# Two transformer blocks on one core: the convolved input projections with held weights, 512-column matmuls and four PSUM banks

### What does this kernel compute?

```python
u = rmsnorm(h, mix_pre_g)
z, xbc, dt_raw, q, k, v, gate_logits = split(u @ w_in)
xbc = silu(causal_dwconv(xbc, conv_w, conv_b))     # 4 taps along the rows, 3072 channels
dt  = softplus(dt_raw + dt_bias)
y   = ssd_chunked(x, dt, -exp(a_log), B, C)        # x, B, C: 2048, 512, 512 channels of xbc
y   = rmsnorm((y + d_skip * x) * silu(z)) * norm_g @ w_branch
```

### What does the change do?

Each 128-channel half of an x unit gets a bank of its own. Its eight held weight blocks of WH move XTH and XTL together (512 columns) and its eight of WL move XTH (256 columns) into the bank's second half. ScalarE copies that second half out (`x_low_part`), VectorE adds it to the first (`x_sum`) at the head of the item, and the taps read the sum in SBUF. Transposes and copies of pairs of units stand together at the odd units. The running sums go to bank 7, ahead of the seventh x unit.

```diff
+        XLOW, XSUM = XDEC, T1
+        def x_bank(n, f):
+            return ((0, 4) if n < 4 else (0, 2))[n % 2] + f
 # ScalarE
+            def x_low_part(n, f):
+                act.wait_ge(w_used, U_XZ + X_AT[n] + 1) if f else act.wait_ge(x_block, n + 1)
+                if n:
+                    act.wait_ge(x_sums, 2 * n + f - 1)
+                nc.scalar.activation(XLOW[:, f * TOK:(f + 1) * TOK], PS[x_bank(n, f)][:, TOK:2 * TOK],
+                                     ACT.Copy).then_inc(x_low, 1)
...
-                    act.wait_ge(w_used, c + 1)
+                    x_low_part(n, 0)
+                    x_low_part(n, 1)
+                    act.wait_ge(x_sums, 2 * n + 2)
...
-                                                   PS[n % 2][:, f * TOK:(f + 1) * TOK], ACT.Identity,
+                                                   XSUM[:, f * TOK:(f + 1) * TOK], ACT.Identity,
 # VectorE
+            def x_sum(n, f):
+                dve.wait_ge(x_low, 2 * n + f + 1)
+                if n:
+                    dve.wait_ge(conv_done, n)
+                tt(XSUM[:, f * TOK:(f + 1) * TOK], PS[x_bank(n, f)][:, 0:TOK], XLOW[:, f * TOK:(f + 1) * TOK],
+                   ALU.add).then_inc(x_sums, 1)
...
+                    if n == 6:
+                        dve.wait_ge(cums, 1)
+                        own.inc(nc.vector.tensor_copy(CUM, PS[7][:, 0:64]))
+                        nc.vector.tensor_copy(EX_ROW, PS[7][:, 0:128]).then_inc(cum_cols, 1)
+                    x_sum(n, 0)
+                    x_sum(n, 1)
                     dve.wait_ge(conv_1, n + 1)
...
-                            ins = stt(dst, PS[n % 2][:, f * TOK:(f + 1) * TOK - back], COLS[:, j:j + 1], dst,
+                            ins = stt(dst, XSUM[:, f * TOK:(f + 1) * TOK - back], COLS[:, j:j + 1], dst,
...
-                    if 1 <= n <= 8:
-                        x_keep(n - 1)
+                    if 1 <= n <= 9 and n % 2:
+                        if n > 1:
+                            x_keep(n - 2)
+                        if n < 9:
+                            x_keep(n - 1)
 # TensorE
+            def held_block(c, b, bank):
+                blocks = [slice(k * 256 + b * P, k * 256 + (b + 1) * P) for k in range(KD)]
+                for k, ws in enumerate(blocks):
+                    mm(PS[bank], WH[:, slot(c), ws], XT[:, k, :, :].rearrange("p u t -> p (u t)"), start=k == 0,
+                       stop=False)
+                for k, ws in enumerate(blocks):
+                    ins = mm(PS[bank][:, TOK:2 * TOK], WL[:, slot(c), ws], XTH[:, k, :], start=False, stop=k == KD - 1)
+                return ins
...
-                    if n > 1:
-                        pe.wait_ge(conv_done, n - 1)
-                    channels(c, n % 2, None if n else turn_step_sizes)
-                    if n == 2:
-                        pe.wait_ge(dt_raw, 1)
-                    if 1 <= n <= 8:
+                    if n == 6:
+                        pe.wait_ge(a_ok, 1)
+                        pe.wait_ge(x_kept, 4)
+                        # the running sums, into bank 7 (were after unit 5, into bank 3)
...
+                    pe.wait_ge(w_lo, c + 1)
+                    for f in range(2):
+                        if f and n == 0:
+                            turn_step_sizes()
+                        if f and n % 2 and 3 <= n <= 9:
+                            turn_x(n - 2)
+                        if n in (1, 5):
+                            pe.wait_ge(z_kept, 2 if n == 1 else 4)
+                        if n > 1:
+                            pe.wait_ge(x_sums, 2 * (n - 2) + f + 1)
+                        held_block(c, f, x_bank(n, f)).then_inc(w_used if f else x_block, 1)
+                    if n % 2 and n < 9:
                         turn_x(n - 1)
...
-                        pe.wait_ge(conv_done, 11)
+                        pe.wait_ge(x_sums, 21)
```

More of the change, by code:

```diff
@@ L58 @@
 Z_AT = {(n, h): m for m, (k, n, h) in enumerate(XZ) if k == "z"}
+X_AT = {n: m for m, (k, n, h) in enumerate(XZ) if k == "x"}
 DT_AT = XZ.index(("dt", 0, 0))
@@ L251, in program @@
         CUM = DT[:, 4, :]
+        EX_ROW = EX[:].rearrange("p a t h -> p (a t h)")
         XDT, XDEC, STATE, Y = (SCAN[:, 512 * n:512 * n + 512] for n in range(4))
         T1, B0 = SCR[:, 2048:2560], SCR[:, 2560:3072]
+        XLOW, XSUM = XDEC, T1
         DT_LOW, DT_SUM = B0[0:SSD_HEADS, 0:TOK], B0[0:SSD_HEADS, TOK:2 * TOK]
@@ L319, in program @@
             sem, ("conv_first_tap", "conv_done", "conv_silu", "x_turned", "x_kept"))
+        x_block, x_low, x_sums = map(sem, ("x_first_block", "x_low_kept", "x_sums"))
         dt_raw, z_kept, qkv_kept = map(sem, ("dt_raw", "z_kept", "qkv_kept"))
@@ L713, in _ @@
                     if n == 6:
-                        act.wait_ge(cums, 1)
-                        nc.scalar.activation(CUMT[:], PS[3][0:2 * SSD_HEADS, P:2 * P], ACT.Copy).then_inc(cum_kept, 1)
-                    act.wait_ge(w_used, c + 1)
+                        act.wait_ge(cum_cols, 1)
+                        nc.scalar.activation(CUMT[:], PS[7][0:2 * SSD_HEADS, P:2 * P], ACT.Copy).then_inc(cum_kept, 1)
+                    x_low_part(n, 0)
+                    x_low_part(n, 1)
+                    act.wait_ge(x_sums, 2 * n + 2)
                     if n:
@@ L756, in _ @@
             ln_exp()
-            act.wait_ge(cum_cols, 1)
-            nc.scalar.activation(EX[:].rearrange("p a t h -> p (a t h)"), PS[3][:, 0:128], ACT.Exp).then_inc(cums_exp, 1)
+            nc.scalar.activation(EX_ROW, EX_ROW, ACT.Exp).then_inc(cums_exp, 1)
             def qkv(u):
@@ L1413, in _ @@
             nc.vector.tensor_copy(B0, PS[6][:]).then_inc(x_kept, 1)
-            dve.wait_ge(cums, 1)
-            nc.vector.tensor_copy(CUM, PS[3][:, 0:64]).then_inc(cum_cols, 1)
             dve.wait_ge(cums_exp, 1)
@@ L1897, in block @@
                     pe.wait_ge(w_lo, c + 1)
[L1898 to L1904, removed]
+                    return held_block(c, b, bank)
                 def turn_hidden():
@@ L2057, in turn_x @@
                 pe.wait_ge(conv_silu, n + 1)
+                if n == 1:
+                    pe.wait_ge(dt_raw, 1)
+                if n == 5:
+                    pe.wait_ge(cum_kept, 1)
                 if n >= 2:
@@ L2067, in _ @@
                 if kind == "x":
-                    if n > 1:
-                        pe.wait_ge(conv_done, n - 1)
-                    channels(c, n % 2, None if n else turn_step_sizes)
-                    if n == 2:
-                        pe.wait_ge(dt_raw, 1)
-                    if 1 <= n <= 8:
+                    if n == 6:
+                        pe.wait_ge(a_ok, 1)
+                        pe.wait_ge(x_kept, 4)
+                        for k, tri in enumerate((UPTO, AFTER)):
+                            for v in range(NT):
+                                mm(PS[7][:, k * 64 + v * 32:k * 64 + (v + 1) * 32], tri, DT[:, 3, v * 32:(v + 1) * 32],
+                                   start=True, stop=True)
+                        mm(PS[7][0:2 * SSD_HEADS, P:2 * P], DT[:, 3, :], UPTO, start=True, stop=True).then_inc(cums, 1)
+                    pe.wait_ge(w_lo, c + 1)
[10 more added lines that the diff above has]
+                    if n % 2 and n < 9:
                         turn_x(n - 1)
@@ L2082, in _ @@
                 elif n:
[L2083 to L2092, removed]
+                    first_half(c, (4, 5), lambda t: pe.wait_ge(x_sums, 7 + t) if n == 2 else pe.wait_ge(z_kept, 5 + t))
                 if (kind, n, h) == ("x", 11, 0):
```

### Where does the old version spend its time?

How to read it: one execution, slowest core, us unless ns; L and a number is a source line. 1 busy time by engine, 2 the same in 40 slices (tenths; PEclk the granted TensorE clock), 3 DMA queues, 4 the chain that set the end, 5 groups by cost and what they waited for, 6 DMA issues and landing times.

```text
span 1105.2 us, 14814 instructions
## 1 busy us (share of the span) xinstructions
PE 1096.5 (99%) x6052; PEld 936.5 (85%) x6052; DVE 771.5 (70%) x903; ACT 618.9 (56%) x884; POOL 37.4 (3%) x67
## 2 busy tenths in 40 slices
PE   9999999999999999999999999999999999999997
PEld 7888888899999987788878888888978788888886
DVE  5866766687767778868768666675785667776665
ACT  7544445564577756665455444456776636444443
POOL 0000000000001100000000000000021100000000
PEclk9999999999999999999999999999999999999999
DMA  9755654755666545345565665645644445655550
GB/s 332 237 191 190 190 191 157 233 178 186 187 188 197 178 147 210 125 154 198 168 210 194 191 190 190 191 153 181 196 148 134 171 152 191 191 190 190 190 190 39
DMA packets 131667, 202.27 MB, mean 183 GB/s; under 512 B 5088, under 2 KB 98272, under 8 KB 131344
## 3 DMA queue, kind: packets, MB, share of 16 engines
q1 hardware_dynamic: 127776, 189.63, 53.0%
q0 software_dynamic: 2672, 10.65, 2.8%
q10 hardware_dynamic: 1152, 1.05, 0.3%
HBM read 200.24 MB, written 1.08 MB: 182 GB/s over the span
## 4 chain that ended last, share of the span: by engine, by line
PE 97%; DMA 1%; DVE 1%; ACT 0%; ACTq 0%; issue 0%; DVEq 0%
PE TOP L1900 20%; PE ACC L1829 14%; PE ACC L1831 14%; PE ACC L1830 14%; PE TOP L1903 10%; PE TOP L1829 5%; PE TOP L1831 5%; PE TOP L1830 5%; PE ACC L2144 1%; PE TOP L1745 1%; PE TOP L2333 1%; PE TOP L2318 1%; DMA RAW<-in_ffn_w_up 1%; DMA RAW<-in_w_in 1%; PE TOP L1969 0%; PE TOP L1767 0%
## 5 line engine op out<-in xcount | busy, mean ns | idle before, releaser
L1106 DVE TENSOR_TENSOR WL<-RAW,WH 128x2048 fp32r<-128x2048 f32 (+3 forms) x177 | 400.0, 2263 | 109.2 <-ACT WH L499 108.8
L499 ACT ACTIVATE WH<-RAW 128x2048 fp32r<-128x2048 f32 (+1 forms) x179 | 337.5, 1890 | 66.9 <-DMA RAW<-in_ffn_w_gate 29.0
L1900 PE MATMUL TOP<-XT,WH 128*128 128x512 f32 x960 | 239.9, 392 | 0.0
L1900 PEld LDWEIGHTS TOP<-XT,WH 128*128 128x128 f32 x960 | 174.3, 189 | 32.4
L1829 PE MATMUL ACC<-WH,KTH 128*128 128x512 f32 (+1 forms) x452 | 178.6, 395 | 0.0
L1830 PE MATMUL ACC<-WL,KTH 128*128 128x512 f32 (+1 forms) x452 | 175.6, 389 | 0.0
L1831 PE MATMUL ACC<-WH,KTL 128*128 128x512 f32 (+1 forms) x452 | 175.6, 389 | 0.0
L1903 PEld LDWEIGHTS TOP<-XT,WL 128*128 128x128 f32 x960 | 131.0, 190 | 9.4
L1903 PE MATMUL TOP<-XT,WL 128*128 128x256 f32 x960 | 133.9, 282 | 0.0
L545 ACT ACTIVATE SCR<-TOP 128x512 f32<-128x512 f32 x60 | 35.8, 597 | 164.0 <-PE TOP L1903 164.0
L1831 PEld LDWEIGHTS ACC<-WH,KTL 128*128 128x128 f32 x452 | 84.8, 188 | 17.9
(11 more groups left out here) (312 smaller groups left out, 1453.7 us busy)
## 6 DMA issues: line engine op xcount, KB each, us to landing
RAW<-in_w_in SPq DMA_DIRECT2D x50, 1024.0 KB, 5.1
RAW<-in_ffn_w_down SPq DMA_DIRECT2D x22, 1024.0 KB, 4.9
RAW<-in_ffn_w_gate SPq DMA_DIRECT2D x20, 1024.0 KB, 5.3
RAW<-in_ffn_w_up SPq DMA_DIRECT2D x20, 1024.0 KB, 5.4
RAW<-in_w_down SPq DMA_DIRECT2D x11, 1024.0 KB, 4.9
RAW<-in_w_gate SPq DMA_DIRECT2D x10, 1024.0 KB, 5.3
RAW<-in_w_up SPq DMA_DIRECT2D x10, 1024.0 KB, 5.4
RAW<-in_ssd_w_branch SPq DMA_DIRECT2D x8, 1024.0 KB, 5.0
```

Source lines behind the costliest of these rows:

```text
L499: nc.scalar.activation(WH[:, s, 0:n], RAW[:, s, 0:n], ACT.Copy).then_inc(w_hi, 1)
L1106: tt(WL[:, s, 0:n], RAW[:, s, 0:n], WH[:, s, 0:n].bitcast(F32), ALU.subtract).then_inc(w_lo, 1)
L1900: mm(PS[bank], WH[:, slot(c), ws], XT[:, k, :, :].rearrange("p u t -> p (u t)"), start=k == 0, stop=False)
```

### How long did it take before?

| what | value |
|---|---|
| time, median of 3 | 1106.55 us |
| span of the profiled execution | 1105.2 us |
| busy over the span: PE, DVE, ACT | 1096.5, 771.5, 618.9 us |
| stage from 214 to 316 us: PE, DVE, ACT busy | 101.88, 79.86, 56.26 us of 102.00 |
| granted TensorE clock in that stage | 1.00 |
| first tap of a unit on ScalarE, two instructions (L722) | 1.02 us |
| Silu of a unit, 512 columns (L733) | 0.63 us |
| VectorE add of 256 columns from PSUM (L1348) | 0.41 us |
| VectorE tap, 255 columns, from PSUM (L1399) | mean 478 ns |
| VectorE same operation, 256 columns, all in SBUF (L1504) | mean 478 ns |

### Faster or slower?

Change in run time: +0.58%.

The changed kernel takes 1113.06 us, median of 5 runs (1112.81 to 1114.14), against 1106.85 us for the kernel before in the same comparison: a ratio of 1.0058, 95% interval 1.0048 to 1.0069. It is slower by 6.2 us. The profiled execution's span is 1111.0 us, against 1105.2 before.

The account below looks back on a forecast made before the run. The prediction took TensorE to bound the convolved-input stage; 5.8 us of late transposes plus 0.6 for the running sums less 1.0 given back made about 5.4 us slower. It forecast 1111.5 us, range 1107.0 to 1114.5.

Parts of the forecast that it names:

- The limit: Convolved-input stage: TensorE, busy 101.88 of 102 us at full clock, so only its issue time and new waits move the end.
- the gain of the held form: TensorE's input units: 2.79 us a block, 5.58 us a unit against 5.76, saving about 2.1 us over twelve units.
- VectorE's round and the decay rates: Input units: 7.3 us a round against TensorE's 6.0, then 4.36 us of rates; fifth unit's transposes end 5.8 us late.
- The wait after the second unit: TensorE waits to transpose a Silu output right after the second unit, as after the fourth and sixth; no separate size.
- The running sums' wait of 0.6 us: Ahead of the running sums, waiting for the fourth unit's copy adds 0.6 us.
- The 1.0 us that six later units give back: Later part of the input stage: six later units give back 1.0 us of the delay.
- The way to the other side: Input stage: four banks and the split lead absorb VectorE's lag, transposes never wait, and the time is 1104.5 us.

### Why it became slower, and where the prediction held

**The main cause.** The change puts two adds between the end of a unit's products and ScalarE's first convolution tap, and VectorE, which does the adds, then stands idle for 1.16 us in every unit until that tap is done. Its round per unit becomes 6.7 to 7.3 us, where TensorE needs 5.7 to 6.0. It falls behind over the four units in a row, then spends 4.35 us on the decay rates, and TensorE waits for Silu outputs 1.7 us after the fourth unit and 3.5 us after the sixth. With the adds left out the kernel took 1106.04 us, against 1113.06 as changed and about 1106.8 before. With the adds kept and only the first tap freed from them it took 1107.37 us. Both are shown on the chip; the second separates the idle wait from the work of the adds, which alone costs about 1.1 us of stage (102.85 us against 101.78).

**The sum.** The stage grew from 102.35 to 108.73 us, by 6.4. Runs split this into three: 1.1 us for the new banks and the paired transposes (the old products in the new banks, without adds: 103.47 us), less 1.7 us saved by the held form (the same with the held form: 101.78 us), and 7.0 us for the adds. The 7.0 us are 5.2 us of waits for the two late Silu outputs, 1.5 us of matmuls at half clock behind the longer wait, and 0.2 us that no listed wait accounts for.

**The limit, and the gain of the held form: mechanism right, size slightly off.** The prediction took TensorE's issue as the limit and 2.79 us a block against 2.88, so 2.1 us in all. Each block does take 2.79 us. With the old three products put into the new banks, without adds, the stage took 103.47 us against 101.78 with the held form: 1.7 us. From the second unit on the held form saved 1.9 us; the first unit holds the waits for the step sizes and for z, whatever the form, and came out 0.2 us longer with it (7.63 us against 7.43). The Trainium skill, "TensorE: Matmul & The Clock Gate", section "Back-to-back issue gap", gives 2.5 ns over the streaming time of a lone matmul at the full clock. By that a block would gain only about 0.02 us, an estimate, 0.5 us in all. The traces do not agree: there the starts of 256-column matmuls lie 0.12 us apart and those of 512 columns 0.23, and by these rows more is saved.

**VectorE's round and the decay rates: right in the main.** The prediction had 7.3 us a unit with an idle wait of 1.1, the fifth unit's Silu done at 262.7 us and TensorE 5.8 us late behind its transposes. Measured: 7.33 with a copy but 6.74 without, so the 7.3 does not hold for every unit; a wait of 1.16; the Silu done at 262.15; and the next matmul 5.7 us late (262.97 against 257.30). The stage started 0.57 us earlier in this execution (213.94 against 214.51), so counted from its start the Silu came when forecast, at 262.7, and the next matmul 6.2 us late, 0.4 of which are transposes that ran slower, 0.76 us against 0.35. With the rates cut short the kernel took 1109.46 us: 3.6 us of the loss hang on them.

**The wait after the second unit: failed.** The prediction put it at the transposes, for the first Silu. Instead the second unit itself started 1.1 us late, since its banks 4 and 5 still held z, which ScalarE had yet to read. By the time its products ended the first Silu was done, so the sum hardly moved; the bank's earlier user had been left out.

**The running sums' wait of 0.6 us: not there, and the clock in its place.** After the 3.5 us of standstill the granted clock was 0.50, the lower of its two levels of 1.2 and 2.4 GHz, and the transposes and the z unit behind it took 7.43 us where they take 5.89 at the full clock: 1.5 us lost. In that time the awaited copy got done, at about 268.8 us, and the running sums started at 269.64 without a wait. The prediction had no term for the clock. With the rates cut short the wait of 0.6 us showed up, at the full clock. The 1.0 us that six later units give back was 0.9.

**The number.** The forecast terms, 5.8 + 0.6 - 1.0, make 5.4 us, where the stage grew by 6.4: 1.5 more for the clock, 0.6 less for the running sums. The stated 1111.5 us also lies 0.45 below what these terms give on the 1106.55 us of before, 1111.95. The measured 1113.06 us lies within the stated range, but that the missing clock and the absent wait offset each other in part was luck.

**The way to the other side.** That banks and split lead would absorb the lag (1104.5 us) did not happen. No matmul of this stage waits for a bank that the convolution still needs, but TensorE still has to transpose each Silu output in its program order. Moving the fifth unit's transposes behind the z unit did not help either: 1115.94 us, with a wait of 4.35 us at the running sums, which need the fourth unit copied out by the same late VectorE.

**Left open.** Whether the first tap could read the bank itself while VectorE adds was not tried. The Trainium skill, "PSUM — Partial Sum Buffer", section "PSUM bank collisions raise a hardware error", says that two engines must not access one bank in the same partitions at the same time, reads included; no run here shows it. The first tap that was freed from the adds read the low half alone, so that kernel is a measurement, not a version to use.

### What carries over to other kernels?

Before an operation is put at the head of a chain between engines, add up the round of each engine in order, with the idle waits that the new order opens, and compare it with the round of the engine that sets the pace; a mean busy share (here 80% on VectorE) hides a lag that four units in a row and one long side job build up. Look for the bank's earlier user whenever a product moves to another bank. And where a trace shows the clock of the matmul engine fall behind a standstill, count the slow matmuls as well: here 3.5 us of waiting cost 5.1.

### What did the runs show of the hardware?

After standstills of 1.1 and 1.7 us TensorE's granted clock stayed at 1.00; after 3.5 us it was 0.50 and 0.66 in the next two windows of 2 us, after 4.35 us 0.50 for three such windows, which cost 1.5 and about 2.9 us in slower matmuls. A wait that was 0.8 us longer thus cost about 2.2 us more in all; these are one execution each, and whether the length of the standstill sets how long the clock stays low is not shown. A VectorE tap takes the same time from SBUF as from PSUM: six took 2.70 us from the sum in SBUF and 2.68 from the bank.
